# Half of the experts' low halves made by GpSimd, and half of the output copy by VectorE

## The edit

Low halves of expert units with an even number go to GpSimd, those with an odd number stay with VectorE. The second half of each block's output (512 of 1024 columns) is copied out of PSUM by VectorE instead of ScalarE, and the store waits for both. The points at which VectorE issues low halves move, and GpSimd gets points of its own.

```diff
--- before.py
+++ after.py
@@ -342,7 +342,7 @@
-                    self.low.append("dve" if self.moe[u] else "pool")
+                    self.low.append("dve" if self.moe[u] and i % 2 == 1 else "pool")
@@ -3067,17 +3067,15 @@
-            act.activation(OB[n % 2][:, 0:512], bank.of(("eo", i, n, 0)), ACT.Copy).then_inc(*act_done.done())
+            act.activation(OB[n % 2][:, 0:512], bank.of(("eo", i, n, 0)), ACT.Copy).then_inc(*act_done.done(("ob", i, n)))
             bank.give(("eo", i, n, 0), act_done.now())
-            act.wait_ge(*pe_done.at(("eo", i, n, 1)))
-            act.activation(OB[n % 2][:, 512:1024], bank.of(("eo", i, n, 1)), ACT.Copy).then_inc(*act_done.done(("ob", i, n)))
-            bank.give(("eo", i, n, 1), act_done.now())
...
         def act_store(act, i, n):
             act.wait_ge(*act_done.at(("ob", i, n)))
+            act.wait_ge(*dve_done.at(("ob", i, n)))
@@ -3148,7 +3146,7 @@
                 if n + 1 < NBLK:
-                    lo_upto(dve, "dve", expert_unit(i, n + 1, 1))
+                    lo_upto(dve, "dve", expert_unit(i, n + 1, 0))
                 dve_way_out(dve, i, n)
@@ -3223,15 +3221,27 @@
             if n + 1 < NBLK:
-                lo_upto(dve, "dve", expert_unit(i, n + 1, 2))
+                lo_upto(dve, "dve", expert_unit(i, n + 1, 1))
                 dve_way_in(dve, i, n + 1)
             if n + 2 < NBLK:
                 dve_turn_block(dve, i, n + 2)
             lo_upto(dve, "dve", expert_unit(i, n, 4))
+            dve.wait_ge(*pe_done.at(("eo", i, n, 1)))
+            if n >= 2:
+                dve.wait_ge(*ob_out[n % 2].at(("ob", i, n - 2)))
+            else:
+                dve.wait_ge(*placed.at(("sc", i)))
+            dve.tensor_copy(OB[n % 2][:, 512:1024], bank.of(("eo", i, n, 1))).then_inc(*dve_done.done(("ob", i, n)))
+            bank.give(("eo", i, n, 1), dve_done.now())
             if n + 1 < NBLK:
                 lo_upto(dve, "dve", ("eo", i, n, 1))
 
         def pool_experts(pool, i):
+            lo_upto(pool, "pool", ("wi", i, 0))
+            for n in range(NBLK):
+                if n + 1 < NBLK:
+                    lo_upto(pool, "pool", ("wi", i, n + 1))
+                    lo_upto(pool, "pool", expert_unit(i, n, 4) if n + 2 == NBLK else ("eo", i, n, 1))
             for n in (NBLK - 2, NBLK - 1):
                 pool.wait_ge(*ob_out[n % 2].at(("ob", i, n)))
```

## What the kernel has to compute

```python
def hier_moe(h, wgc, bgc, wgf, bgf, w1, w3, w2):
...
    tv, ti = lax.top_k(jax.nn.softmax(fs, axis=-1), TOP_K_IN_GROUP)
    tv = tv / jnp.sum(tv, axis=-1, keepdims=True)
    eid = gi * EXPERTS_PER_GROUP + ti
    wts = gw * tv
    gates = jnp.sum(jax.nn.one_hot(eid, N_EXPERTS, dtype=f32) * wts[..., None], axis=1)
    a = jnp.einsum('td,edf->tef', t, w1)
    c = jnp.einsum('td,edf->tef', t, w3)
    act = jax.nn.silu(a) * c * gates[:, :, None].astype(t.dtype)
    y = jnp.einsum('tef,efd->td', act, w2)
    return y.reshape(B, S, D)
```

## Baseline

| | |
|---|---|
| median of 3 runs | 3445.15 us (3439.66 to 3449.69) |
| the profiled execution, its own time | 3449.69 us |
| its span | 3447.9 us |
| busy, share of the span | TensorE 94%, VectorE 51%, ScalarE 38%, GpSimd 36% |
| granted TensorE clock, mean | 0.963 of full speed |
| one stretch of 50 us inside the first expert stage | TensorE 50.00 us busy, VectorE 47.49, ScalarE 46.33, GpSimd 0.00, clock 1.00 |

### Its profile

One profiled execution on the slowest core, in us unless ns is written; L12 is line 12 of the kernel. 1 busy time (PEld: TensorE's weight loads), 2 busy tenths in 40 slices (PEclk: granted clock), 3 DMA queues, 4 the chain that ended last, 5 costly groups with the idle time before them and its releaser, 6 DMA issues.

```text
span 3447.9 us, 38392 instructions
## 1 busy us (share of the span) xinstructions
PE 3243.3 (94%) x15192; PEld 2473.8 (72%) x15192; DVE 1747.1 (51%) x2394; ACT 1324.3 (38%) x2055; POOL 1227.1 (36%) x734
## 2 busy tenths in 40 slices
PE   8899988999999999999989998999899899988997
PEld 1666655888888778677778886755678777457786
DVE  3645555653331533324331114556789655667994
ACT  3333323311111422223242223243379633434894
POOL 1334332544443424234254554553400136242001
PEclk9979979999999999999999999999999999999998
DMA  9000001444342112112133232213289721135994
GB/s 362 33 19 25 25 7 43 146 151 148 141 135 82 60 49 80 49 56 68 43 121 98 92 98 67 74 49 124 92 291 337 283 76 62 55 105 198 409 339 152
DMA packets 119602, 417.60 MB, mean 121 GB/s; under 512 B 12928, under 2 KB 17536, under 8 KB 118528
## 3 DMA queue, kind: packets, MB, share of 16 engines
q1 hardware_dynamic: 92640, 324.05, 27.6%
q10 hardware_dynamic: 22176, 74.32, 5.8%
q0 software_dynamic: 4608, 16.78, 1.3%
HBM read 403.04 MB, written 46.66 MB: 130 GB/s over the span
## 4 chain that ended last, share of the span: by engine, by line
PE 77%; DVE 13%; ACT 4%; issue 2%; POOL 2%; DMA 2%; ACTq 0%; DVEq 0%; SPq 0%; POOLq 0%
PE PS L104 75%; DVE SCR L116 2%; DVE SCR L128 2%; PE PS L107 2%; DVE SCR L122 1%; ACT RT L110 1%; DVE XF L122 1%; ACT SCR L110 1%; DVE SM L116 1%; DVE XF L116 1%; ACT WH L110 1%; DVE SCR L119 1%; DMA BF<-in_moe 1%; DVE BF L128 1%; DVE RT L116 1%
## 5 line engine op out<-in xcount | busy, mean ns | idle before, releaser
L104 PE MATMUL PS<-RT,WH 128*128 128x512 f32 (+1 forms) x5728 | 1542.1, 372 | 54.0 <-DVE RT L122 26.4
L104 PEld LDWEIGHTS PS<-RT,WH 128*128 128x128 f32 x5728 | 1043.8, 192 | 294.1 <-issue 46.9
L116 POOL TENSOR_TENSOR WL<-RAW,WH 128x1024 fp32r<-128x1024 f32 x286 | 704.4, 2465 | 881.9 <-ACT WH L110 881.8
L104 PE MATMUL PS<-RT,WL 128*128 128x512 f32 (+1 forms) x2864 | 938.2, 369 | 0.0
L110 ACT ACTIVATE WH<-RAW 128x1024 fp32r<-128x1024 f32 x324 | 340.2, 1055 | 645.9 <-PE PS L104 578.4
L104 PEld LDWEIGHTS PS<-RT,WL 128*128 128x128 f32 x2864 | 499.9, 193 | 58.1
L116 POOL TENSOR_TENSOR RT<-SCR,RT 128x512 fp32r<-128x512 f32 (+2 forms) x174 | 229.5, 1325 | 499.4 <-ACT RT L110 330.2
L104 PE MATMUL PS<-WH,RT 128*128 128x256 f32 (+1 forms) x1528 | 389.2, 335 | 4.7 <-DVE RT L116 3.7
L116 DVE TENSOR_TENSOR SCR<-PS,SCR 128x256 f32<-128x256 f32 (+1 forms) x128 | 68.1, 546 | 495.3 <-PE PS L104 458.8
L104 PEld LDWEIGHTS PS<-WH,RT 128*128 128x128 f32 x1528 | 262.9, 191 | 32.8 <-DVE RT L116 5.7
L122 DVE SCALAR_TENSOR_TENSOR XF<-PS,SM,XF 128x512 f32<-128x512 f32 x240 | 150.0, 658 | 228.8 <-PE PS L104 228.6
(11 more groups left out here) (195 smaller groups left out, 3585.2 us busy)
## 6 DMA issues: line engine op xcount, KB each, us to landing
BF<-in_moe SPq DMA_DIRECT2D x152, 512.0 KB, 5.6
RAW<-in_ff SPq DMA_DIRECT2D x132, 512.0 KB
BF<-in_ada SPq DMA_DIRECT2D x96, 512.0 KB, 5.0
RAW<-in_ret SPq DMA_DIRECT2D x64, 512.0 KB
RAW<-in_moe SPq DMA_DIRECT2D x64, 512.0 KB
XF<-in_moe SPq DMA_DIRECT2D x60, 512.0 KB, 6.9
BF<-placed_in ACTq DMA_DIRECT2D x46, 512.0 KB, 6.6
placed_out<-BF ACTq DMA_DIRECT2D x46, 512.0 KB, 7.2
```

Source lines behind the costliest of these rows:

```text
L104: return NOTHING if self.e is None else self.e.matmul(o, w, x, start=first, stop=last)
L116: return NOTHING if self.e is None else self.e.tensor_tensor(*a)
```

## Measured

Change in run time: +0.96%.

The kernel after took 3476.28 us (median of 4 runs, 3472.68 to 3480.57) against 3442.40 us for the kernel before in the same comparison: +33.9 us, a ratio of 1.0096 with a 95% interval of 1.0077 to 1.0115. Two more executions took 3475.09 us and, the profiled one, 3466.39 us, with a span of 3464.6 us at a mean granted clock of 0.968.

A forecast was written before the change was run, and what follows sets the result against it. TensorE's 9.34 us a block was to give way to GpSimd and VectorE taking turns, 10.9 us: 1.5 us more plus 0.4 for VectorE's order, over 46 blocks +87, less 3, +84: 3529 us, between 3488 and 3590.

The forecast's parts named there:

- TensorE sets the pace of a block: Both expert stages: TensorE starts a block of six weight units every 9.34 us and waits for almost nothing.
- relief for ScalarE and VectorE: Expert stages: less work on these engines is off the path in steady state, worth some 3 us over two layers.
- new work on GpSimd beside VectorE's: Expert stages: low halves on both engines exclude each other in SBUF, 10.9 us a block against 9.34, 1.5 us more.
- the size of a pair of turns: Expert block: GpSimd's low half 2.40 us plus VectorE's 1.22, three of each taking 10.9 us.
- a surcharge for VectorE's order: Expert block: product and activation splits wait behind a blocked low half in VectorE's order, an estimated 0.4 us more.
- the 46 intervals that it counted: Both expert stages: the added time per block was multiplied by 46 blocks, giving +87 us.
- The small gain at the ends: Stage ends: last copy about 0.6 us, one low half before the first matmul 1.14 us; some 3 us over two layers.
- The prediction's strongest case against itself: Expert stages: GpSimd's turns fall into VectorE's PSUM operations and waits, TensorE stays at 9.34 us; 3442 us, within 0.3% chance 0.05.

## Afterwards

### Why the direction was right and the size too large

**What bounds the stage.** The prediction said that TensorE sets the pace of a block at 9.34 us, that relief for ScalarE and VectorE is worth little, and that new work on GpSimd beside VectorE's is what costs. That held. With the copy moved alone, a block stayed at 9.34 us and the kernel at +0.10% (-0.07 to +0.26%).

**The main cause.** The low halves that GpSimd and VectorE make cannot run at the same time: each is a subtraction with two inputs in SBUF, and in the timelines the second to start stands still until the first has ended. With three of the six low halves of a block on GpSimd, it starts one every 3.35 us instead of 2.34, VectorE's take up to 3.44 us instead of 1.22, and three pairs of 3.35 us make a block of 10.05 us. 44 block intervals in two stages at +0.71 us are 31 us, and the wait ahead of each stage grew by 0.9 us: 33 of the measured 33.9 us. With the low halves split and the copy left alone, the kernel was at +1.02% and the block again at 10.05 us. With all six on GpSimd, each took 2.38 us and was never stretched, which rules out that GpSimd is slow there by itself; with four of six, those with no low half of VectorE in between took 2.38 us and the others 3.38, and the block was 11.39 us.

The Trainium skill says the same in "SBUF — State Buffer", section "SBUF: two separate sides": VectorE and GpSimd share a pair of SBUF ports under an exclusive lock, which a VectorE operation with two SBUF inputs needs against a GpSimd operation that reads SBUF, and whose loser blocks fully. This case's traces agree with it: 1.22 us became up to 3.44 us. The section also names VectorE operations in a two-port mode, which `tensor_scalar` can enter; the eight small scalings ahead of the stage, `tensor_scalar` with one tensor input in SBUF, agree with that at 3.75 us for 1.65 beside a GpSimd low half, though no run here shows which mode they ran in.

**The step that failed: the size of a pair of turns.** The prediction took the recorded durations, 2.40 us for GpSimd's low half and 1.22 for VectorE's, 3.62 for a pair, and 10.9 us for three pairs. A recorded duration is not a turn. Queued one behind the other, GpSimd's low halves start every 2.34 us (14.07 / 6, all six on GpSimd) and VectorE's every 1.13 us (2519.22 - 2518.09, just ahead of the first stage of the kernel before), and a pair of one each measured 3.35, another 0.12 less than their sum; that the waiting engine has part of its start behind it by then fits this, but no run took it apart. The rows that it used held a hint: VectorE's blocked operation of 0.69 us ended only 0.54 us behind GpSimd's. Three pairs are 0.8 us shorter than assumed: 36 us over 44 intervals.

**The second: a surcharge for VectorE's order.** It added 0.4 us a block because the product and the splits that TensorE needs stand behind blocked low halves. Here that cost nothing: the block of the first stage is 3 x 3.35 us. GpSimd's queue never ran dry there, so all of VectorE's PSUM operations ran inside GpSimd's turns, which have to pass anyway. That is another 18 us too many. With the 46 intervals that it counted for 44, another 4 us, these terms come to 57 us. The forecast of 3529 us was 53 us above the measured 3476.28; the ends of the stages, below, make up 5 us of the other sign.

**The small gain at the ends.** It counted a gain of 3 us over both stages for a shorter copy at a stage's end and one low half less ahead of its first matmul. TensorE's wait ahead of each stage grew instead, from 5.7 to 6.6 us, because GpSimd's low half started just before VectorE's eight scalings and held them for 2.1 us, where the low half given away had saved 1.1.

**The other side.** The prediction's strongest case against itself was that GpSimd's turns would fall into VectorE's PSUM operations and TensorE stay at 9.34 us. It was half true: they do, and it is what kept the loss at 0.7 us a block, but the turns alone are longer than TensorE's block.

**What the sum of turns does not explain.** With two of six low halves on GpSimd, two pairs of 3.35 us and two more low halves of VectorE at 1.13 are 9.0 us, under TensorE's 9.34, and the kernel still took +1.39% (block 10.34 us), no better than with three of six at +0.96 to +1.02%. GpSimd had gaps and VectorE had none (49.86 us busy of 50), so VectorE's queue set the pace there. Beside its low halves it holds 2.5 us of PSUM work a block, which GpSimd does not hold up, but which is free only where a turn of GpSimd lies over it. With three of six all of it did (34.9 of 34.9 us, from 2560 to 2700 us); with two of six only 14.9 of 33.6 us did, 1.1 us a block. An estimate from these numbers, four low halves at 1.13, 2.5 of PSUM work and two turns at 2.34, less those 1.1 and 0.12 for each pair, gives 10.3 us. The copy was always among the covered part. That is why taking it out of that kernel left the block at 10.3 us: VectorE stood still for 4.0 us a block in place of 3.4. Why GpSimd's two turns fall so much on low halves was not settled.

### What to carry to other kernels

Before work is handed from VectorE to GpSimd to balance them, add up the turns of both for what has two inputs in SBUF, and compare the sum with the stage's pace; the engines' separate loads do not show it. A sum above the pace was a loss in every run here. A sum below it does not promise that there is none, as 9.0 us against 9.34 became 10.34 here: the queue of the relieved engine grows by every turn that falls on one of its two-input operations. Take the pace of instructions in a queue (start to start), not their recorded durations. And where the engine that is relieved wasn't setting the pace, as here with both VectorE and ScalarE, even a perfect division has nothing to win.

### What the hardware showed that was not expected

- Handing over less made it no faster: with two of six low halves on GpSimd a block took 10.34 us, with three of six 10.05, because GpSimd's turns covered all of VectorE's PSUM work with three (34.9 of 34.9 us) and less than half of it with two (14.9 of 33.6).
- Busy time can be standing time. VectorE read 50.00 us busy in 50 with three low halves a block and 49.80 with six, the output copy with it in both: the profile's busy share did not fall when half of that work was taken away.
- A VectorE operation that reads PSUM and writes SBUF was not held by GpSimd at all: 0.41 us for 256 columns and 0.68 for 512, beside a GpSimd subtraction of 3.38 us.
